# The first feed-forward's up projection: 36 of 44 weight panels as seven block products in groups of four

### Which function is being tuned?

```python
def rmsnorm(x, g, eps=EPS):
    xf = x.astype(jnp.float32)
    y = xf * lax.rsqrt(jnp.mean(xf * xf, axis=-1, keepdims=True) + eps)
    return (y * g.astype(jnp.float32)).astype(x.dtype)

def conv_ffn(h, w_up, conv_w, conv_b, w_down):
    gu = h @ w_up
    gate, up = gu[..., :D_FF], gu[..., D_FF:]
    gate = lax.conv_general_dilated(
        gate, conv_w[:, None, :], window_strides=(1,), padding=[(CONV_WIDTH - 1, 0)],
        dimension_numbers=('NWC', 'WIO', 'NWC'), feature_group_count=D_FF) + conv_b
    return (jax.nn.gelu(gate, approximate=False) * up) @ w_down

# in first_block:
    x = x + conv_ffn(rmsnorm(x, ffn_norm_g[l]), w_up[l], conv_w[l], conv_b[l], w_down[l])
```

### What was edited?

Eight panels (four tiles) stay as they were. The other 36 panels are nine groups of four (two gate and two up panels; 2, 4 and 3 groups in the three chunks). A group is seven products P1, Q5, P6, P2, P7, Q3, R4, each of 24 matmuls of 256 columns, on quarters and sums of quarters of x. For this x is normalised once (`normalise`), its sums are made (`sums_of_x`), and eight pairs of high and low parts (`xn_hi`, `xn_rest`), all by VectorE and ScalarE while the eight plain panels and the first group run. Of four weight sums in a group, or in a half of the down units, two are made by accumulating transfers that GpSimd issues, and two by VectorE (`second_sum1`, `fourth_sum1`). The weights of the groups come from a new array `up1`.

```diff
+PLAIN1 = 8
+GROUPS1 = (2, 4, 3)
...
+    def normalise(k):
+
+        m, j = divmod(k, 2)
+        tokens = lambda ap: ap.rearrange("p (h c) -> p h c", h=2)
+        ins = V.scalar_tensor_tensor(b.xn[j][:, 0:2, m, :], tokens(b.x[:, k, :]), col(b, "ffn_norm_g", k),
+                                     tokens(b.rrow1[:]), ALU.mult, ALU.mult)
...
+    for t in range(PLAIN1 // 2):
+        a = t % 2
+        evac_row1(Up1(2 * t), b.gb[:, a, :], 2 * t % 4)
+        item_lo1(2 * t + RING)
+        if t == 1:
+            for k in range(4):
+                normalise(k)
+        if t == 2:
+            xn_rest("X11T")
+            sums_of_x(True)
+            single_rest1(0, 0)
+        dve.wait_ge(s.evac, E_UP + 2 * t + 1)
+        conv1(t, a)
+        if t == 2:
+            sums_of_x(False)
+        elif t == 3:
+            xn_rest("S1")
+        evac_row1(Up1(2 * t + 1), b.tmp[:, a, :], (2 * t + 1) % 4)
+        item_lo1(2 * t + 1 + RING)
+        if t == 1:
+            for k in range(4, KT):
+                normalise(k)
+        elif t == 2:
+            sum_rest1(0, 0)
+            second_sum1(Block1(0, 0, P6))
+        elif t == 3:
+            xn_rest("Q3")
+        dve.wait_ge(s.gelued, t + 1)
+        dve.wait_ge(s.evac, E_UP + 2 * t + 2)
+        V.tensor_tensor(b.mix1[:, 2 * a:2 * a + 2, :], b.tmp[:, a, :].rearrange("p (h c) -> p h c", h=2),
+                        b.cb[:, a, :].rearrange("p (h c) -> p h c", h=2), ALU.mult).then_inc(s.acted, 1)
+        if a:
+            combine1(0, t // 2)
...
+        for i in range(GROUPS1[c]):
...
+            if own.number == 0:
+                xn_rest("S2")
+                xn_rest("X12")
+                xn_rest("X11")
+            else:
+                block_lo1(at(P2))
+            if before:
+                block_mult1(Block1(c, i - 1, P2))
+                block_mult1(Block1(c, i - 1, R4))
+            fourth_sum1(at(R4))
+            if before:
+                combine1(c, pair)
+            block_lo1(at(P7))
...
+            if pair is not None:
+                single_rest1(c, pair)
+            block_lo1(at(Q3))
+            if pair is not None:
+                sum_rest1(c, pair)
+            block_lo1(at(R4))
...
+            block_gate1(at(P7))
...
+            block_lo1(following[1])
+            second_sum1(following[1])
+            block_gate1(at(Q3))
+            conv1(PLAIN1 // 2 + 2 * own.number, 0)
+            conv1(PLAIN1 // 2 + 2 * own.number + 1, 1)
+            block_lo1(following[2])
...
+    def block1(c, i, product, opens=False):
...
+        for m in range(PAIRS2):
+            for n in range(2):
+                at = M * m + P * n
+                ins = three(b.ps[:, bank, M * n:M * n + M], b.wh[:, p.slot, at:at + P], b.wl[:, p.slot, at:at + P],
+                            high[:, m, :], low[:, m, :], opens and m == 0 and n == 0, m == PAIRS2 - 1)
+        ins.then_inc(s.panel_done, 1)
...
+    for v in range(PLAIN1):
+        up1(v)
     for c in range(CHUNKS1):
-        for v in range(2 * TILES1[c]):
-            up1(c, v)
+        for i in range(GROUPS1[c]):
+            own = Block1(c, i, P1)
+            n = own.number
+            pe.wait_ge(s.row_ready, 2)
+            pe.wait_ge(s.acted, PLAIN1 // 2 + 2 * max(n - 1, 0))
+            block1(c, i, P1, opens=True)
+            pe.wait_ge(s.evac, evacs1(n))
+            if c:
+                pe.wait_ge(s.taken1.sem, s.taken1.at(6 * (c - 1) + 4 + own.bank))
+            block1(c, i, Q5, opens=True)
+            pe.wait_ge(s.block_copied1.sem, s.block_copied1.at(3 * n + 1))
+            block1(c, i, P6)
+            block1(c, i, P2)
+            pe.wait_ge(s.block_copied1.sem, s.block_copied1.at(3 * n + 3))
+            block1(c, i, P7)
+            block1(c, i, Q3)
+            pe.wait_ge(s.evac, evacs1(n) + 2)
+            block1(c, i, R4)
```

More of the change, by code:

```diff
@@ L49 @@
 UNITS2 = 14
-UNITS1 = CHUNKS1 * UNITS2
+BLOCKS2 = 7
+ITEMS1 = [PLAIN1 * (c == 0) + BLOCKS2 * n + UNITS2 for c, n in enumerate(GROUPS1)]
+UNITS1 = sum(ITEMS1) - PLAIN1
 P_U, P_VA, P_POOL, P_Q, P_K, P_V, P_GATE, P_PROJ, P_WOUT, P_UP = 0, 2, 4, 6, 10, 14, 18, 42, 50, 58
-P_END1 = P_UP + 2 * FT1 + UNITS1
+P_END1 = P_UP + sum(ITEMS1)
 (P_QA, P_KA, P_VA2, P_PAIRS, P_GLR, P_VG, P_XV, P_WOUT2, P_XQ, P_XO,
@@ L127, with __init__ @@
 class Up1:
-    def __init__(self, c, v):
-        self.index = P_UP + 2 * FIRST1[c] + UNITS2 * c + v
+    def __init__(self, v):
+        self.index = P_UP + v
         self.slot = self.index % RING
-        self.row = P_UP + 2 * FIRST1[c] + v
-        self.stage, self.round = self.row % RING, self.row // RING + 1
+        self.stage, self.round = self.index % RING, self.index // RING + 1
+class Block1:
+    def __init__(self, c, i, product):
+        self.c, self.i, self.product = c, i, product
+        self.number = sum(GROUPS1[:c]) + i
+        self.half = half_of1(c, i)
+        self.bank = 1 - self.half
+        self.pair = PLAIN1 // 4 * (c == 0) + i
+        self.lap = c + [half_of1(d, n) for d in range(c + 1) for n in range(GROUPS1[d] if d < c else i)].count(self.half)
+        self.index = P_UP + sum(ITEMS1[:c]) + PLAIN1 * (c == 0) + BLOCKS2 * i + product
+        self.slot = self.index % RING
+        self.width = D
 class Unit1:
@@ L141, in __init__ @@
         self.c, self.j, self.half = c, j, (j // 2) % 2 if j < P6A else j % 2
-        self.index = P_UP + 2 * FIRST1[c] + UNITS2 * c + 2 * TILES1[c] + j
+        self.product = BLOCK_OF_UNIT[j]
+        self.lap = c + [half_of1(d, n) for d in range(c + 1) for n in range(GROUPS1[d])].count(self.half)
+        self.index = P_UP + sum(ITEMS1[:c + 1]) - UNITS2 + j
         self.slot = self.index % RING
@@ L145, in __init__, with half_of1, uses_of1, summed_by1 @@
         self.width = T * len(self.pairs)
+def half_of1(c, i):
+    return 1 - (GROUPS1[c] - 1 - i) % 2
+def uses_of1(h):
+    groups = sum(half_of1(c, i) == h for c, n in enumerate(GROUPS1) for i in range(n))
+    return groups + CHUNKS1
+def summed_by1(p, product):
+    n = sum(2 * g + 4 for g in GROUPS1[:p.c])
+    if isinstance(p, Unit1):
+        return n + 2 * GROUPS1[p.c] + 2 * (product == R4) + p.half + 1
+    return n + 2 * p.i + (product == R4) + 1
+def next_use1(c, h, i=None):
+    if i is None:
+        return Block1(c + 1, next(n for n in range(GROUPS1[c + 1]) if half_of1(c + 1, n) == h), P1)
+    return Block1(c, i + 2, P1) if i + 2 < GROUPS1[c] else Unit1(c, P1A + 2 * h)
+def weights1(dram, p, r):
+    if isinstance(p, Unit1):
+        return dram["down1"][p.c, r, :, D * p.half:D * p.half + p.width]
+    return dram["up1"][p.number, r]
 class Up2:
@@ L306, in semaphores @@
     s.x_in = named(" ".join(f"x_raw_in{n}" for n in range(4)))
-    s.raw_in1 = [Counted(sem, 16) for sem in s.x_in]
+    uses = [uses_of1(h) for h in range(2)]
+    sums = 2 * sum(GROUPS1) + 4 * CHUNKS1
+    s.block_in1 = ([Counted(sem, 16) for sem in s.x_in],
+                   [Counted(s.line_in, 32), Counted(s.lines_out, 32), Counted(s.first_in, 16), Counted(s.early_in, 64)])
+    s.base_in1 = Counted(s.consts_in, 16), Counted(s.vec_in, 16)
+    s.block_copied1, s.xn_ready = Counted(s.m_summed, KT), Counted(s.yab_written, 4)
+    s.xn_hi, s.xn_lo = Counted(s.m_hi, KT), Counted(s.m_ready, KT)
     s.combined1 = Counted(s.va_gelu, 1)
@@ L322, in semaphores @@
     s.combined = Counted(s.va_gelu, 1 + FT1 // 2)
-    s.summed = Counted(s.v_normed, 1 + 8 * CHUNKS1)
+    s.summed = Counted(s.v_normed, 1 + sums)
     s.taken = Counted(s.ln_pow, 1 + 6 * CHUNKS1)
@@ L571, in weight_block, with weight_block1, evacs1, xn_block @@
     return b.raw[:, {P1: 0, P7: 1, Q3: 2, P2: 3, R4: 3}[p.product], p.half, :]
+def weight_block1(b, p):
+    if p.product in (Q5, P6):
+        return b.raw_sum[:, p.half, 0:p.width]
+    return b.raw1[:, {P1: 0, P7: 1, Q3: 2, P2: 3, R4: 3}[p.product], p.half, 0:p.width]
+def evacs1(number):
+    return E_UP + PLAIN1 + 4 * number
+XN_READY = {"X11T": 1, "X12": 1, "X22": 1, "X11": 1, "S3": 2, "S1": 2, "S2": 2, "Q3": 2}
+XN_HI = ("X11T", "S1", "Q3", "S2", "S3", "X12", "X11", "X22")
+XN_LO = ("X11T", "S1", "Q3", "S2", "X12", "X11", "S3", "X22")
+def xn_block(b, name):
+    part, n = {"X21": (0, 0), "X11": (0, 1), "X11T": (0, 1), "X22": (1, 0), "X12": (1, 1),
+               "S1": (0, 0), "S3": (0, 1), "S2": (0, 2), "Q3": (1, 2)}[name]
+    return b.xn[part][:, n, :, :]
+def xn_parts(b, name):
+    xh, xl = x_quarters(b.hh), x_quarters(b.hl)
+    spare = xh[:, :, 0, 0, :], xl[:, :, 0, 0, :]
+    return {"X11T": (b.x11h[:], b.x11l[:]),
+            "X11": (xh[:, :, 0, 1, :], xl[:, :, 0, 1, :]), "X12": (xh[:, :, 1, 1, :], xl[:, :, 1, 1, :]),
+            "X22": (xh[:, :, 1, 0, :], xl[:, :, 1, 0, :]), "S1": (b.sums_hi[:, 0, :, :], b.s1l[:]),
+            "S2": (b.sums_hi[:, 1, :, :], spare[0]), "S3": (b.sums_hi[:, 2, :, :], spare[1]),
+            "Q3": (b.sums_hi[:, 3, :, :], b.q3l[:])}[name]
 def summed_by(p, product):
@@ L633, in load_row, with base1 @@
```

(313 more changed lines are left out.)

119 lines of the change are left out of this document (73 added, 46 removed).

### What does the profiler show before the change?

The page is one execution under the profiler, slowest core; times in us unless marked ns, Lnnn a source line. Parts: engine busy times, 40 slices in busy tenths (PEclk is TensorE's granted clock), DMA queues, the critical chain, the costliest instruction groups (busy, mean ns, idle before and its releaser), DMA issues.

```text
span 1450.4 us, 21047 instructions
## 1 busy us (share of the span) xinstructions
PE 1439.9 (99%) x7932; PEld 1230.3 (85%) x7932; DVE 1062.1 (73%) x1598; ACT 697.2 (48%) x996; POOL 41.4 (3%) x45
## 2 busy tenths in 40 slices
PE   9999999999999999999999999999999999999998
PEld 7878788888889988988988888788888889999896
DVE  6837674686669667867977887866656598978888
ACT  6214554324344333434734655525435665748474
POOL 0000000000000000000000000000000000010100
PEclk9999999999999999999999999999999999999999
DMA  6723222233630631331143333223223346585861
GB/s 235 240 87 102 80 70 84 89 99 102 213 92 5 199 102 44 117 106 41 51 139 102 101 102 117 77 73 117 58 59 102 131 112 194 151 247 140 228 149 73
DMA packets 45768, 167.88 MB, mean 116 GB/s; under 512 B 4937, under 2 KB 5449, under 8 KB 44021
## 3 DMA queue, kind: packets, MB, share of 16 engines
q1 hardware_dynamic: 38112, 144.20, 31.2%
q0 software_dynamic: 3456, 12.58, 4.9%
q10 hardware_dynamic: 4116, 9.96, 2.0%
HBM read 164.59 MB, written 6.06 MB: 118 GB/s over the span
## 4 chain that ended last, share of the span: by engine, by line
PE 98%; DVE 1%; DMA 0%; issue 0%; ACT 0%; SPq 0%; POOLq 0%; POOL 0%; ACTq 0%
PE ps L1572 31%; PE ps L1574 30%; PE ps L1573 30%; PE ps L1723 1%; PE ps L1736 1%; PE ps L3195 1%; PE ps L1613 0%; DMA x<-x_dram 0%; DVE y L2855 0%; PE ps L1606 0%; PE ps L3215 0%; PE ps L3350 0%; PE ps L3227 0%; PE ps L1781 0%; PE ps L3295 0%
## 5 line engine op out<-in xcount | busy, mean ns | idle before, releaser
L1572 PE MATMUL ps<-hh,wh 128*128 128x512 f32 (+1 forms) x1040 | 396.7, 381 | 0.3 <-DVE wl L1058 0.3
L1574 PE MATMUL ps<-hh,wl 128*128 128x512 f32 (+1 forms) x1040 | 390.0, 375 | 0.0
L1573 PE MATMUL ps<-hl,wh 128*128 128x512 f32 (+1 forms) x1040 | 389.9, 375 | 0.0
L764 ACT ACTIVATE wh<-stage 128x1024 fp32r<-128x1024 f32 x130 | 137.1, 1057 | 235.2 <-PE ps L1574 230.3
L1572 PEld LDWEIGHTS ps<-hh,wh 128*128 128x128 f32 x1040 | 195.9, 188 | 39.4 <-issue 4.1
L1574 PEld LDWEIGHTS ps<-hh,wl 128*128 128x128 f32 x1040 | 195.8, 188 | 35.7
L1573 PEld LDWEIGHTS ps<-hl,wh 128*128 128x128 f32 x1040 | 196.1, 189 | 32.1
L1058 DVE TENSOR_TENSOR wl<-stage,wh 128x1024 fp32r<-128x1024 f32 x129 | 157.3, 1221 | 45.8 <-ACT wh L764 45.4
L1572 PE MATMUL ps<-wh,xch 128*128 128x512 f32 x224 | 87.2, 389 | 0.0
L1573 PE MATMUL ps<-wl,xch 128*128 128x512 f32 x224 | 87.2, 389 | 0.0
L1574 PE MATMUL ps<-xch,wl 128*128 128x256 f32 x308 | 87.2, 283 | 0.0
(11 more groups left out here) (411 smaller groups left out, 2930.5 us busy)
## 6 DMA issues: line engine op xcount, KB each, us to landing
stage<-stream_dram SPq DMA_DIRECT2D x174, 512.0 KB, 3.6
raw<-down_dram SPq DMA_DIRECT2D x12, 1024.0 KB, 7.6
raw<-up_dram SPq DMA_DIRECT2D x24, 512.0 KB, 7.8
raw<-down_dram SPq DMA_DIRECT2D x24, 512.0 KB, 5.7
bias_lines<-bias_line ACTq DMA_DIRECT2D x1, 3840.0 KB
raw<-down_dram SPq DMA_DIRECT2D x4, 768.0 KB, 4.9
raw_sum<-up_dram SPq DMA_DIRECT2D x6, 512.0 KB, 3.8
raw_sum<-up_dram POOLq DMA_DIRECT2D x6, 512.0 KB, 8.4
```

The source lines that it names most:

```text
L764: A(parts_of(b, p)[0], b.stage[:, p.stage, :], ACT.Copy).then_inc(s.hi_ready, 1)
L1572: MM(out, wh, xh, start=start, stop=False, skip_group_check=True)
L1573: MM(out, wh, xl, start=False, stop=False, skip_group_check=True)
L1574: return MM(out, wl, xh, start=False, stop=stop, skip_group_check=True)
```

### How long did it take before?

| what | value |
| --- | --- |
| median of three runs | 1452.38 us |
| profiled execution: time / span | 1452.14 us / 1450.4 us |
| TensorE matmul busy | 1439.9 us (99%), 7932 matmuls |
| VectorE busy | 1062.1 us (73%), 1598 instructions |
| ScalarE busy | 697.2 us (48%), 996 instructions |
| chain that ended last | TensorE 98%, VectorE 1% |
| up panels of chunk 1, 505 to 587 us | VectorE busy 62.21 of 82 us, ScalarE 34.84 |
| down units of chunk 0, 460 to 505 us (with some up panels) | VectorE busy 30.78 of 45 us |

### Faster or slower?

Run time stayed within half a per cent, up by 0.33%.

| | median | runs | lowest to highest |
| --- | --- | --- | --- |
| before | 1452.15 us | 9 | 1451.96 to 1453.39 us |
| after | 1457.05 us | 9 | 1456.74 to 1457.54 us |

The ratio is 1.0033 (95% interval 1.0023 to 1.0043): the kernel became slower by 4.9 us, although TensorE has less to do. The page of the kernel after: span, engines, granted clock in 40 slices, and the chain by engine.

The account below looks back on a forecast made before the run. The prediction took TensorE to set the pace, with VectorE's added work outlasting it in the groups and delaying the start. Terms: -18 + 12 at the start + 12 over three handovers + 4 in the groups = +10 us, 1462 us, between 1448 and 1471.

Parts of the forecast that it names:

- VectorE's sum for a group: In one group VectorE's passes add up to 20.7 us against TensorE's 20.2, plus about 1 us waiting for ScalarE.
- TensorE's saving: Over the nine groups: each falls from 22.1 to 20.2 us, removing at most some 18 us of TensorE's work.
- The standing at the start: Before the first product TensorE stands about 12 us, from 405.3 to 417.5 us or later, for VectorE's queue.
- The groups: Each group should settle near 21.5 us; the sum counts 4 us lost in the groups.
- The three handovers: After each chunk's last group the down units' second half waits 3 to 5 us for activations; 12 us over three.
- The other outcome that the forecast allowed for: Handovers and groups find slack in the four-slot ring, only the start's 12 us is lost: 1446 us; faster, chance 0.22.

### Why was the prediction right in its direction and wrong in its size?

Forecast were 1462 us, 9.6 us slower; measured 4.9 us slower, inside the stated range of 1448 to 1471 us. The main cause of the slowdown is the one that was named: before the first block product VectorE must normalise x, make its sums and split them, in a queue that also takes out, convolves and multiplies the eight plain panels. TensorE finished those panels at about 404.9 us and could start the first product only at 417.3 us: 12.4 us of standing against some 14.5 us that the nine groups save. With VectorE's twelve passes over x left out (a constant in place of normalised x) the kernel took 1449.1 us, and with the first product's wait for the fourth plain tile dropped as well 1446.2 us, both under the 1452.3 us of the kernel before. With that wait alone dropped it took 1453.8 us: TensorE then stood 6.6 us at the second product.

The step that failed is VectorE's sum for a group. The forecast added up single passes to 20.7 us and about 1 us of waiting, more than TensorE's 20.2 us, so that groups would settle near 21.5 us and hand over late: 4 us in the groups and 12 us at the three handovers, where the down units of a chunk wait for its last activations. The runs showed 20.16 us per group in chunks 1 and 2, TensorE's own pace, and 4.15 us for all three handovers: some 12 us less than these two terms. A saving taken 3.5 us too large and 2.7 us of slow clock left out are errors the other way and hid half of that.

Point by point:

- **TensorE's saving**, forecast 18 us, was 14.5 us. The forecast's own steps give 9 × 1.92 = 17.3 us. The step between 512-column matmuls was read as 0.23 us; over a whole stretch it is 0.2268 us, and that rounding, multiplied by 864, is the other 2.8 us.
- **The standing at the start**, forecast about 12 us, was 12.4 us. The queue that sets it was named rightly, but that the number came out so close is partly luck. The forecast summed 44 us of pass durations from the row of 1/rms on and no waits; VectorE was busy 40.4 us and waited 2.8 us for ScalarE's copies, with short gaps 43.5 us in all. What the durations put too high, the waits that were left out made up for.
- **The clock** was not in the forecast. After the standing the granted clock was 0.50, the 1.2 GHz level, and for 6 us matmuls came every 0.21 instead of 0.12 us: 2.7 us. With TensorE kept busy by useless matmuls through the same standing the clock stayed at 1.00 and the loss was all but gone from the trace (40.4 us for the two groups of chunk 0 in place of 43.1); the time fell to 1455.2 us. The Trainium skill ("TensorE: Matmul & The Clock Gate", section "Why this matters for your kernels") advises against idle gaps between bursts of matmuls, because the engine falls back to the lower clock; the trace agrees, with 12.4 us idle and then 0.50.
- **The groups**, forecast to settle near 21.5 us each and to lose 4 us in all, took 20.16 us each in chunks 1 and 2. (Nine groups at 21.5 us would have lost about 12 us; the forecast gave no reason for counting 4.) The sizes of the passes were right, their durations add up to 20.6 us in the trace, but the passes overlap: one of 1.22 us is followed by the next after 1.14 us, and VectorE was busy 19.05 us in a group. With 0.9 us of waiting for ScalarE's part of the convolution, which was forecast as about 1 us, it just fits into 20.16 us. The Trainium skill ("Vector Engine (DVE) Microarchitecture Reference", section "5.2 Measured stream behaviour on trn2") gives 1.0417 ns per column and about 75 ns per instruction after overlap, which makes an estimate of 1.14 us for 1024 columns; the trace agrees, with 1.13 to 1.14 us.
- **The three handovers**, forecast 12 us, cost 4.15 us (1.1, 0.7 and 2.3). The error is the same: VectorE was thought to enter them several us late, after groups that outlast TensorE's, but it kept TensorE's pace (in chunk 1 the convolution of the second group began at 541.54 us and that of the last, the fourth, at 581.86 us: two group times of 20.16 us). What is left is the work on the last pair of tiles: 3.5 of the 4.15 us are waits that ended with VectorE's low parts of that pair's activations.

So the sum was -14.5 + 12.4 + 2.7 + 4.15 = +4.75 us where -18 + 12 + 12 + 4 = +10 us had been forecast. The other outcome that the forecast allowed for, 1446 us because groups and handovers find slack, was right about the groups and nearer about the handovers; it missed the smaller saving, the clock and the 4.15 us. No run changed the work on the last pair alone, so what a shorter handover would bring is not shown.

### What carries over to other kernels?

When a scheme saves matmuls by preparing operands on another engine, put the preparation as a queue in time: what must be done before the first matmul of the new kind, from when it can begin, and what else that engine owes meanwhile. Here the steady state fitted, with some 0.2 us to spare per group beside the wait for ScalarE's part of the convolution, and one preparation at the start ate most of the saving. The first product's wait asked for more than the product needed, but dropping it alone gave back only 3.3 us. Sum a busy engine's work by the steps from one start to the next, not by single durations, and keep the digits of a step that is multiplied by hundreds.
